# Router logits with the router weights held stationary in four column groups, summed by a 0/1 product

## The chip, the cores and the metric

The kernel runs on one NeuronCore of a Trainium2 chip. All times are device microseconds of that core. The number that is predicted is the median time of runs of the whole program, beside the median of the kernel before.

## What is computed

One inference step of a hybrid decoder layer: 1024 prompt tokens and 64 sample tokens, model dimension 1024. The mixers (gated MLP, forgetting attention, sparse attention, short convolution) give `mixed`; the change lies in what follows them, between the output projection and the experts.

```python
def post_block(x, mixed, w_out, ln_g, ln_b, w_router, w_gate, w_up, w_down):
    x = layer_norm(DEEPNORM_ALPHA * x + mixed @ w_out, ln_g[0], ln_b[0])
    return layer_norm(DEEPNORM_ALPHA * x + moe(x, w_router, w_gate, w_up, w_down), ln_g[1], ln_b[1])

def moe(x, w_router, w_gate, w_up, w_down):
    xt = x.reshape(-1, x.shape[-1])
    probs = jax.nn.softmax(jnp.matmul(xt, w_router, preferred_element_type=f32), axis=-1)
    ...   # best group of 4 experts, its two best experts, gate weights
    h = jax.nn.silu(jnp.einsum('nd,edf->nef', xt, w_gate)) * jnp.einsum('nd,edf->nef', xt, w_up)
    y = jnp.einsum('nef,efd->nd', h * gate.astype(h.dtype)[..., None], w_down)
```

There are 16 experts, so `xt @ w_router` is (1088 x 1024) times (1024 x 16), all in float32.

## The kernel before

The program is written engine by engine, each with its own list of instructions in fixed order, joined by semaphores. The tokens lie in nine tiles: eight of 128 rows and a last one of 64 (`TILES = 9`, `rows_of`). The model dimension is cut into eight slices of 128 (`KD = 8`).

After the mixers comes a loop over the nine tiles on TensorE. In round t it turns two slices of the mixed rows of the next tile (`turn_mix(t + 1)`, L1933), does the output projection of tile t (`mix_out(t)`, L1958, 16 products of 512 columns), and turns the normalised rows of the tile before (`turn_x1(t - 1)`, L1970, eight transposes into two banks of PSUM). Around it VectorE adds the residual and normalises (`add_residual`, `center`, `norm`), ScalarE takes the squares and the root (`deviation`), and both copy the turned rows into `x1T`: ScalarE four slices (`after_turn`, L1335), VectorE the other four (`copy_x1T`, L2577).

The router logits of tile t are made by `logits(t)` (L1918): eight products, one for each slice of the model dimension, with 128 tokens of `x1T` stationary and 16 columns of `w_r` moving, accumulated into 16 columns of PSUM bank 5. They are called at the head of `turn_mix`, so that the logits of tile t - 3 lie between two projections in rounds 3 to 7 (tiles 0 to 4). Tiles 5, 6 and 7 come in one piece behind the last projection, then the last tile is turned, and its logits follow.

When all are there (`logits_done`), VectorE copies them out of PSUM (L2612) and goes through a long chain of small steps that choose two experts for each token and sort the tokens into slots. Only then does the loop over the slot tiles begin, in which the experts' weights are used. In front of L2612 VectorE prepares constants (L2601 to L2610), behind its copy of the last tile. SyncE's queue loads `w_r` (L887), then `w_out`, and stores the normalised rows, the first expert's weights being loaded behind those stores.

Of the kernel before, what the change touches and what calls it, by code (L numbers as in the profile page):

```python
# [37 lines left out]
def build(nc, x_prompt, x_sample, cache_fox_kv, cache_fox_logf, cache_nsa_kv, state_nsa_win, state_conv,  # L38
# [34 lines left out]
    with ctx:  # L73
# [204 lines left out]
        split_consts = sem("split_consts")  # L278
        ones3_zero = sem("ones3_zero")
        rows_cleared = sem("rows_cleared")  # L280
# [133 lines left out]
        fin_s = sb("fin_s", [P, 5])  # L414
        w_r = sb("w_r", [P, KD, NE])
        R_R = R_UV + 2 * TILES * P
# [20 lines left out]
        x1T_dve = sem("x1T_dve")  # L437
        x1T_act = sem("x1T_act")
        logits_done = sem("logits_done")
        rmax_ready = sem("rmax_ready")  # L440
# [207 lines left out]
        def tok0(t):  # L648
            return t * P
# [100 lines left out]
        def _(sp):  # L750
# [125 lines left out]
            for b in range(NB):  # L876
# [9 lines left out]
                       4 * NPG, 4 * NPG, fox_cache_in)  # L886
            sp.dma_start(w_r[:], w_router.rearrange("(k p) e -> p k e", p=P)).then_inc(router_in, 16)  # L887
            sp.wait_ge(so_ready, 3)
# [59 lines left out]
        def _(pool):  # L948
# [15 lines left out]
            pool.memset(fox_shift, 0.0).then_inc(split_consts, 1)  # L964
            pool.memset(ones3[:], 0.0).then_inc(ones3_zero, 1)
            pool.wait_ge(ones3_zero, 1)
            for p in range(2):
# [10 lines left out]
            pool.memset(lf_new[:], 1.0).then_inc(pool_step, 1)  # L978
            pool.wait_ge(pool_step, 9)

# [31 lines left out]
            pool.memset(ws_s[:], 0.0).then_inc(pool_step, 1)  # L1012
            pool.wait_ge(pool_step, 10)
            pool.wait_ge(ws_masked, 1)
# [79 lines left out]
        def _(act):  # L1094
# [236 lines left out]
            def after_turn(t):  # L1331
# [4 lines left out]
                               psum[6][:].rearrange("p (k n) -> p k n", k=4)[:, :, 0:n]).then_inc(x1T_act, 1)  # L1336

            act.wait_ge(ys_ready, 1)
            for t in range(TILES + 1):
                if t < TILES:  # L1340
                    deviation(t)
                if t >= 1:
                    after_turn(t - 1)
            act.wait_ge(rmax_ready, 1)
            pv = probs[:].rearrange("p t e -> p (t e)")
# [74 lines left out]
        def _(pe):  # L1420
# [489 lines left out]

            def logits(t):
                n = rows_of[t]
                if t == 0:
                    pe.wait_ge(router_in, 16)
                pe.wait_ge(x1T_dve, t + 1)
                pe.wait_ge(x1T_act, t + 1)
                for k in range(KD):
                    ins = nc.tensor.matmul(psum[5][0:n, 2 * P + t * NE:2 * P + (t + 1) * NE], x1T[:, k, tok0(t):tok0(t) + n],  # L1918
                                           w_r[:, k, :], start=(k == 0), stop=(k == KD - 1))
                if t == TILES - 1:  # L1920
                    ins.then_inc(logits_done, 1)

            def turn_mix(t):
                n = rows_of[t]
                if t == 0:
                    pe.wait_ge(kt_act, len(units) // 2)
                    pe.wait_ge(kt_dve, len(units) // 2)
                else:
                    pe.wait_ge(mix_dve, t)
                if t >= 4:  # L1930
                    logits(t - 4)
                for k in range(2):
                    ins = nc.tensor.transpose(psum[4][:, k * P:k * P + n], uv[0:n, t, k * P:(k + 1) * P], ident[0:n, 0:n])  # L1933
                ins.then_inc(mix_turned, 1)
# [39 lines left out]
            turn_mix(0)  # L1974
            for t in range(TILES):
                if t + 1 < TILES:
                    turn_mix(t + 1)
                mix_out(t)
                if t >= 1:
                    turn_x1(t - 1)  # L1980
            for t in range(TILES - 4, TILES - 1):
                logits(t)
            turn_x1(TILES - 1)
            logits(TILES - 1)


# [79 lines left out]
        def _(dve):  # L2066
# [311 lines left out]
            def sample_masks():  # L2378

                dve.wait_ge(masks_ready, 11)  # L2380
                nc.vector.tensor_scalar(new_m[:], same[:], -NEG, NEG, ALU.mult, ALU.add)
                link(nc.vector.tensor_reduce(left_f[:], same[:].rearrange("p (b t) -> p t b", b=NB), AX.X, ALU.add))
                nc.vector.tensor_scalar(left_m[:], left_f[:], NEG, None, ALU.mult)
                nc.vector.tensor_copy(spread_bf[:], spread[:])
                link(nc.vector.tensor_reduce(head_m[:], ident[:].rearrange("p (b h t) -> p h b t", b=4, h=H), AX.XY, ALU.add))
                dve.wait_ge(lf_ready, 2)
                for g in range(2):
                    v = lf_new[:, g, :].rearrange("p (b h t) -> p b h t", b=4, h=H)
                    for b in range(4):
                        nc.vector.tensor_tensor(v[:, b], v[:, b], lf[0:NS, :, NT:NT + 1].to_broadcast([NS, H, TN]), ALU.mult)  # L2390
# [219 lines left out]
            link(V.memset(probs[:], 0.0))  # L2610
            dve.wait_ge(logits_done, 1)
            link(V.tensor_copy(probs[:, 0:NT, :], psum[5][:, 2 * P:2 * P + NT * NE].rearrange("p (t e) -> p t e", t=NT)))  # L2612
# [216 lines left out]
```

## Time and profile before

| what | value |
|---|---|
| median of 3 runs | 1202.98 us (1201.7 to 1204.54) |
| profiled execution, first to last instruction | 1197.8 us |
| TensorE busy | 1117.2 us, 93% |
| VectorE, ScalarE, GpSimd busy | 491.9, 412.4, 134.1 us |
| mean granted clock of TensorE | 0.952 of full speed |

The profiled execution has no time of its own beside its span; the median of the runs is 5.2 us above that span, which is what lies around the first and the last instruction. TensorE's 93% is a mean over stages: within the loop over the nine tiles it is busy all the time, in the choice of experts behind it hardly at all.

### The profile page before, as it was taken

What the parts mean: (1) busy time and instruction counts of PE and PEld (TensorE: products, weight loads), DVE (VectorE), ACT (ScalarE), POOL (GpSimd) and SP (SyncE); (2) the same over time, 40 slices, a digit from 0 to 9 for tenths busy, and PEclk for the clock granted to TensorE, in tenths of its full rate; (3) what the DMA queues carried; (4) which work ended last, traced back from release to release, by engine and by line L of the source; (5) the groups of instructions that cost most, each with busy time, mean ns of one, the idle gap of its engine ahead of it and who ended that gap; (6) DMA issues with size and microseconds to landing.
All of it is one profiled execution on the core that took longest, in us unless ns stands there. A gap on an engine that the chain in (4) does not pass through costs nothing.

```text
span 1197.8 us, 15007 instructions
## 1 busy us (share of the span) xinstructions
PE 1117.2 (93%) x4726; PEld 599.6 (50%) x4727; DVE 491.9 (41%) x1009; ACT 412.4 (34%) x761; POOL 134.1 (11%) x201
## 2 busy tenths in 40 slices
PE   8999999999999979999999799999489999999991
PEld 7646755444555434445555445555444444444440
DVE  2112434346544442342235313334612656565664
ACT  0101333447222144443433101111023565656563
POOL 4100000000000010000000000000002334343432
PEclk9999999999999879999999889999579999999996
DMA  8313332532110041015432635212376579888822
GB/s 251 91 36 112 101 141 71 183 128 54 71 70 1 3 75 45 28 54 19 125 87 71 202 117 175 59 48 80 126 251 213 197 261 388 297 291 271 301 100 80
DMA packets 120298, 157.90 MB, mean 132 GB/s; under 512 B 30618, under 2 KB 93402, under 8 KB 120218
## 3 DMA queue, kind: packets, MB, share of 16 engines
q1 hardware_dynamic: 92778, 103.98, 28.4%
q10 hardware_dynamic: 16416, 30.17, 7.0%
q0 software_dynamic: 11056, 23.10, 5.6%
q8 instruction: 31, 0.51, 0.2%
q14 instruction: 17, 0.14, 0.0%
HBM read 139.47 MB, written 52.73 MB: 160 GB/s over the span
## 4 chain that ended last, share of the span: by engine, by line
PE 64%; DMA 11%; DVE 7%; issue 7%; SPq 4%; ACT 3%; POOL 1%; ACTq 1%; POOLq 0%; DVEq 0%
PE psum_all L1447 19%; PE psum_all L1958 10%; PE psum_all L1563 8%; DMA arena<-slot_rows,partner_now 5%; PE psum_all L1518 4%; PE psum_all L1594 3%; PE psum_all L1628 3%; PE psum_all L2044 2%; DMA arena<-x_scratch,tok_now 2%; PE psum_all L1652 2%; DVE arena L2741 1%; SPq L789 1%; SPq L792 1%; PE psum_all L1620 1%; DMA arena<-in_w_out 1%
## 5 line engine op out<-in xcount | busy, mean ns | idle before, releaser
L1447 PE MATMUL psum_all<-arena 128*128 128x512 f32 (+7 forms) x800 | 232.4, 462 | 0.0
L2044 PE MATMUL psum_all<-arena 128*128 x400 | 180.0, 603 | 3.0 <-DMA arena<-in_w_exp_gate 1.4
L1447 PEld LDWEIGHTS psum_all<-arena 128*128 128x128 f32 (+1 forms) x800 | 129.4, 180 | 89.4 <-issue 63.2
L1958 PE MATMUL psum_all<-arena 128*128 128x512 f32 (+1 forms) x288 | 121.2, 604 | 0.2 <-DMA arena<-in_w_out 0.2
L2044 PEld LDWEIGHTS psum_all<-arena 128*128 128x128 f32 x400 | 75.4, 194 | 90.3 <-issue 90.2
L1117 ACT ACTIVATE psum_all<-psum_all,neg_max 128x128 f32<-128x128 f32 (+7 forms) x96 | 65.7, 684 | 136.6 <-DVE neg_max L2176 136.2
L1563 PE MATMUL psum_all<-arena 128*128 128x512 f32 (+1 forms) x288 | 100.5, 504 | 0.0
L2032 PE MATMUL psum_all<-arena 128*128 x200 | 90.4, 594 | 1.1 <-ACT arena L1392 1.1
L1958 PEld LDWEIGHTS psum_all<-arena 128*128 128x128 f32 (+1 forms) x288 | 51.3, 188 | 63.9 <-issue 63.2
L1563 PEld LDWEIGHTS psum_all<-arena 128*128 128x128 f32 x288 | 48.0, 196 | 49.1 <-issue 48.7
L2176 DVE TENSOR_REDUCE neg_max<-psum_all 128x1 f32<-128x128 f32 (+7 forms) x96 | 65.1, 719 | 1.7
L1518 PE MATMUL psum_all<-arena 64*128 64x512 f32 (+3 forms) x288 | 61.5, 510 | 3.2 <-ACT psum_all L1117 3.2
L1156 ACT COPY arena<-psum_all 128x512 f32<-128x512 f32 (+7 forms) x42 | 19.3, 464 | 120.5 <-PE psum_all L1447 120.5
L1245 ACT ACTIVATE arena<-psum_all 128x1024 f32<-128x1024 f32 (+1 forms) x36 | 34.3, 953 | 67.9 <-PE psum_all L1601 39.3
L1026 POOL COPY tok_now<-slot_tok 128x1 int32 (+1 forms) x27 | 5.2, 193 | 464.1 <-DVE slot_tok L2707 420.4
L1327 ACT ACTIVATE psum_all<-arena,ln_s 128x1024 f32<-128x1024 f32 (+1 forms) x9 | 10.1, 1119 | 131.9 <-DVE ln_s L2546 131.9
L2032 PEld LDWEIGHTS psum_all<-arena 128*128 128x128 f32 x200 | 36.0, 190 | 37.8 <-issue 37.8
L2166 DVE TENSOR_TENSOR psum_all<-psum_all,causal_m 128x256 f32<-128x256 f32 x48 | 20.6, 430 | 80.7 <-PE psum_all L1518 67.7
L1021 POOL MEMSET arena<- 128x4096 bf16 x1 | 3.5, 3516 | 388.6 <-DMA out<-arena 388.6
L2536 DVE SCALAR_TENSOR_TENSOR arena<-arena,psum_all 128x1024 f32<-128x1024 f32 x8 | 9.8, 1222 | 89.0 <-PE psum_all L1958 89.0
L1365 ACT COPY arena<-psum_all 128x512 f32<-128x512 f32 x24 | 14.1, 586 | 89.3 <-DVE fin_s L2748 80.6
L1518 PEld LDWEIGHTS psum_all<-arena 64*128 64x128 f32 x288 | 27.8, 190 | 26.6 <-issue 20.2
(414 smaller groups left out, 1487.2 us busy)
## 6 DMA issues: line engine op xcount, KB each, us to landing
slot_rows<-slot_rows ACTq DMA_DIRECT2D x8, 2048.0 KB, 8.7
arena<-in_w_exp_gate SPq DMA_DIRECT2D x16, 1024.0 KB, 8.4
arena<-in_w_exp_up SPq DMA_DIRECT2D x16, 1024.0 KB, 11.7
arena<-in_w_exp_down SPq DMA_DIRECT2D x16, 1024.0 KB, 14.3
slot_rows<-arena ACTq DMA_DIRECT2D x24, 512.0 KB, 6.1
arena<-in_x_prompt SPq DMA_DIRECT2D x16, 512.0 KB, 4.2
arena<-in_w_in SPq DMA_DIRECT2D x2, 2048.0 KB, 11.4
arena<-in_cache_nsa_kv SPq DMA_DIRECT2D x64, 64.0 KB, 1.8
```

Source lines behind the costliest of these rows:

```text
L1117: nc.scalar.activation(v, v, ACT.Exp, bias=neg_max[:, col:col + 1], accum_out=row_sum[:, col:col + 1]).then_inc(st_summed, 1)
L1245: nc.scalar.activation(PW[:, u % 3].rearrange("p b n -> p (b n)")[:, 0:w], banks(2 * (u % 2), 2)[:, 0:w], ACT.Exp).then_inc(w_exp, 1)
L1447: ins = nc.tensor.matmul(row_bank(j)[p0:p0 + n, 0:cn], xT[:, k, tok0(t):tok0(t) + n], wv[:, k, c0:c0 + cn], start=(k == 0), stop=(k == KD ...
L1518: ins = nc.tensor.matmul(S[p][:, lo[p]:c1], q, k, start=True, stop=(kind == "nsa"), skip_group_check=True, tile_position=(DH * p, 0))
L1563: ins = nc.tensor.matmul(d_bank(i)[:, 0:cn], wv[:, k, part * P:(part + 1) * P], xT[:, k, c0:c0 + cn], start=(k == 0), stop=(k == KD - 1))
L1594: nc.tensor.matmul(S[:].rearrange("p (h n) -> p h n", h=H), nsaT_k[half(p), ks], nsaT_q[half(p), :, c * P:(c + 1) * P], start=True, stop=F ...
L1628: ins = nc.tensor.matmul(O[half(p), 0:2 * P].rearrange("d (i q) -> d i q", i=2), v, ph[:, p], start=(kt == 0 and b == 0), stop=False, skip ...
L1652: ins = nc.tensor.matmul(dst[:, 0:n], cmp_w1[:, c, l, :], units[:, c, r, u0:u0 + n], start=(l == 0), stop=(l == CMP_LEN // 2 - 1))
L1958: ins = nc.tensor.matmul(psum[2 * (t % 2) + i][p0:p0 + n, :], lhs, wo[:, k, i * 512:(i + 1) * 512], start=(k == 0), stop=(k == KD - 1), ti ...
L2032: ins = nc.tensor.matmul(psum[2 + half][:], h_T[:, f, :], arena[:, bass.ds(w_at + (KD * 2 * F + f * D + half * 512), 512)], start=(f == 0) ...
L2044: ins = nc.tensor.matmul(psum[0][:], xT_slot[:, k, :], arena[:, bass.ds(w_at + k * 2 * F, 2 * F)], start=(k == 0), stop=(k == KD - 1))
L2176: nc.vector.tensor_reduce(neg_max[:, cols[x]:cols[x] + 1], S[:, x, firsts[x] * P:n * P], AX.X, ALU.max, negate=True).then_inc(st_max, 1)
```

## The change

The roles in the product are swapped. `partial_logits(t)` holds a 128 x 32 piece of `w_r` stationary (16 experts and 16 columns of zeros) and lets the tokens of the tile move, 128 columns. Four slices of the model dimension go to four column groups of the array (`tile_position=(0, 32 * g)`), each with an output of 32 partitions, and the second four slices add to them. What stands in PSUM is then, for each token, four partial sums of each logit, with experts along the partitions. ScalarE copies that block to SBUF (`copy_parts(t)`), and `logits(t)` is one product of it with `part_sum`, a 128 x 16 matrix of zeros and ones, which adds the four groups and turns the result back to tokens along the partitions. `w_r` and the copied blocks lie in the memory of `ws_T`, whose first use is over by then; VectorE makes `part_sum` and the columns of zeros among the masks of the sample group, and the load of `w_r` waits for that. One semaphore is saved elsewhere by using `pool_step` for the clearing of `ones3`.

```diff
+        logit_parts = ws_T[:, 0:2, :]
+        w_r = ws_T[:, 2:4, :].rearrange("p a (k e) -> p (a k) e", e=32)
+        part_sum = sb("part_sum", [P, NE])
...
-            sp.dma_start(w_r[:], w_router.rearrange("(k p) e -> p k e", p=P)).then_inc(router_in, 16)
+            sp.wait_ge(s_masks, 8 * NPG + 1)
+            sp.dma_start(w_r[:, :, 0:NE], w_router.rearrange("(k p) e -> p k e", p=P)).then_inc(router_in, 16)
...
+            def copy_parts(t):
+
+                n = rows_of[t]
+                act.wait_ge(logits_done, 2 * t + 1)
+                if t >= 2:
+                    act.wait_ge(logits_done, 2 * (t - 2) + 2)
+                nc.scalar.copy(logit_parts[:, t % 2, 0:n], psum[5][:, (t % 2) * P:(t % 2) * P + n]
+                               ).then_inc(parts_copied, 1)
...
             for t in range(TILES + 1):
+                if t >= 3:
+                    copy_parts(t - 3)
+                if t == TILES:
+                    copy_parts(t - 2)
                 if t < TILES:
                     deviation(t)
                 if t >= 1:
                     after_turn(t - 1)
+            copy_parts(TILES - 1)
...
-            def logits(t):
+            def partial_logits(t):
+
                 n = rows_of[t]
                 if t == 0:
                     pe.wait_ge(router_in, 16)
+                if t >= 2:
+                    pe.wait_ge(parts_copied, t - 1)
                 pe.wait_ge(x1T_dve, t + 1)
                 pe.wait_ge(x1T_act, t + 1)
-                for k in range(KD):
-                    ins = nc.tensor.matmul(psum[5][0:n, 2 * P + t * NE:2 * P + (t + 1) * NE], x1T[:, k, tok0(t):tok0(t) + n],
-                                           w_r[:, k, :], start=(k == 0), stop=(k == KD - 1))
-                if t == TILES - 1:
-                    ins.then_inc(logits_done, 1)
+                S = psum[5][:, (t % 2) * P:(t % 2) * P + n]
+                for i in range(KD // 4):
+                    for g in range(4):
+                        ins = nc.tensor.matmul(S[32 * g:32 * g + 32, :], w_r[:, 4 * i + g, :],
+                                               x1T[:, 4 * i + g, tok0(t):tok0(t) + n], start=(i == 0),
+                                               stop=(i == KD // 4 - 1), tile_position=(0, 32 * g), skip_group_check=True)
+                ins.then_inc(logits_done, 1)
+
+            def logits(t):
+
+                n = rows_of[t]
+                pe.wait_ge(parts_copied, t + 1)
+                ins = nc.tensor.matmul(psum[5][0:n, 2 * P + t * NE:2 * P + (t + 1) * NE], logit_parts[:, t % 2, 0:n],
+                                       part_sum[:], start=True, stop=True, skip_group_check=True)
+                ins.then_inc(logits_done, 1)
...
             turn_mix(0)
             for t in range(TILES):
+                if t >= 4:
+                    logits(t - 4)
+                if t >= 3:
+                    partial_logits(t - 3)
                 if t + 1 < TILES:
                     turn_mix(t + 1)
...
-            for t in range(TILES - 4, TILES - 1):
-                logits(t)
-            turn_x1(TILES - 1)
+            for t in range(TILES - 3, TILES):
+                logits(t - 1)
+                if t == TILES - 1:
+                    turn_x1(t)
+                partial_logits(t)
             logits(TILES - 1)
...
+                nc.vector.tensor_reduce(part_sum[:], ident[:].rearrange("p (g e) -> p e g", g=4)[:, 0:NE, :], AX.X, ALU.add)
+                nc.vector.memset(w_r[:, :, NE:32], 0.0).then_inc(s_masks, 1)
...
-            dve.wait_ge(logits_done, 1)
+            dve.wait_ge(logits_done, 2 * TILES)
```

On TensorE, between two projections inside the loop, before the change (L1970 turns the normalised rows, L1918 is `logits`, L1933 turns the mixed rows, L1958 is the projection):

```order
L1970 MATMUL psum_all<-ident,arena 128x128 [waits x1T_act,x1T_dve,normed]
L1970 MATMUL psum_all<-ident,arena 128x128 x7
L1918 MATMUL psum_all<-w_r,arena 128x16 [waits x1T_act,x1T_dve,mix_dve]
L1918 MATMUL psum_all<-w_r,arena 128x16 x7
L1933 MATMUL psum_all<-ident,arena 128x128 x2
L1958 MATMUL psum_all<-arena 128x512 [waits std_ready,mix_dve]
```

The same place with the change (L1998 turns the normalised rows, L1949 is the new `logits`, L1940 is `partial_logits`, L1961 turns the mixed rows; `ws_T` is the memory that holds `w_r` and the copied blocks):

```order
L1998 MATMUL psum_all<-ident,arena 128x128 [waits x1T_act,x1T_dve,normed]
L1998 MATMUL psum_all<-ident,arena 128x128 x7
L1949 MATMUL psum_all<-part_sum,ws_T 128x16 [waits parts_copied]
L1940 MATMUL psum_all<-arena,ws_T 32x128 [waits x1T_act,x1T_dve,parts_copied]
L1940 MATMUL psum_all<-arena,ws_T 32x128 x7
L1961 MATMUL psum_all<-ident,arena 128x128 [waits mix_dve]
```

Eight products of 16 moving columns have become one of 16, for the tile before, and eight of 128 into 32 partitions each.

On TensorE behind the last projection (64 rows), before the change:

```order
L1958 MATMUL psum_all<-arena 64x512 x16
L1970 MATMUL psum_all<-ident,arena 128x128 x8
L1918 MATMUL psum_all<-w_r,arena 128x16 x24
L1970 MATMUL psum_all<-ident,arena 128x64 x8
L1918 MATMUL psum_all<-w_r,arena 64x16 x8
L1988 MATMUL psum_all<-arena 128x160
```

The same place with the change:

```order
L1986 MATMUL psum_all<-arena 64x512 x16
L1998 MATMUL psum_all<-ident,arena 128x128 x8
L1949 MATMUL psum_all<-part_sum,ws_T 128x16
L1940 MATMUL psum_all<-arena,ws_T 32x128 x8
L1949 MATMUL psum_all<-part_sum,ws_T 128x16
L1940 MATMUL psum_all<-arena,ws_T 32x128 x8
L1949 MATMUL psum_all<-part_sum,ws_T 128x16
L1998 MATMUL psum_all<-ident,arena 128x64 x8
L1940 MATMUL psum_all<-arena,ws_T 32x64 x8
L1949 MATMUL psum_all<-part_sum,ws_T 64x16
L2022 MATMUL psum_all<-arena 128x160
```

The 24 products of tiles 5 to 7 have become two sets of partial products (tiles 6 and 7; that of tile 5 lies ahead of the last projection) with the summing products of tiles 5, 6 and 7 around them.

On ScalarE at the end of the loop, before the change (L1327 and L1329 are `deviation` of the last tile, L1335 `after_turn`, L1346 the exponential of the router):

```order
L1327 ACTIVATE psum_all,ln_s<-arena,ln_s 64x1024 [waits mean_ready]
L1329 ACTIVATE ln_s<-ln_s,lnc 64x1 [waits act_step]
L1335 COPY arena<-psum_all 128x4x128 [waits x1_turned]
L1335 COPY arena<-psum_all 128x4x64 [waits x1_turned]
L1346 ACT_TABLE_LOAD
L1346 ACTIVATE arena<-arena 128x144 [waits rmax_ready]
```

The same place with the change (L1347 is `copy_parts`, the other lines answer to the ones before):

```order
L1347 COPY ws_T<-psum_all 128x128 [waits logits_done]
L1330 ACTIVATE psum_all,ln_s<-arena,ln_s 64x1024 [waits mean_ready]
L1332 ACTIVATE ln_s<-ln_s,lnc 64x1 [waits act_step]
L1338 COPY arena<-psum_all 128x4x128 [waits x1_turned]
L1347 COPY ws_T<-psum_all 128x128 [waits logits_done] x2
L1338 COPY arena<-psum_all 128x4x64 [waits x1_turned]
L1347 COPY ws_T<-psum_all 128x64 [waits logits_done]
L1363 ACT_TABLE_LOAD
L1363 ACTIVATE arena<-arena 128x144 [waits rmax_ready]
```

The copy for tile 5 stands ahead of the last tile's squares; those for tiles 6 and 7 stand behind its root and behind `after_turn` of tile 7.

## Rows read from the trace of the kernel before

**Rows 1.** The page's head.
```profile
span 1197.8 us, 15007 instructions
```

**Rows 2.** The chain that ended last: start us, us, what; rounds 1 to 8.
```profile
708.46 13.74 PE psum_all L1958 x32
723.29 13.73 PE psum_all L1958 x32
...
739.86 13.73 PE psum_all L1958 x32
...
820.93 7.02 PE psum_all L1958 x32
828.97 5.74 PE psum_all L1918 x48
```

**Rows 3.** Timeline of TensorE between two projections: start us, us, line, form, count.
```profile
736.86 1.04 PE L1970 MATMUL psum_all<-ident,arena 128*128 128x128 f32 x8
...
737.74 1.86 PE L1918 MATMUL psum_all<-w_r,arena 128*128 128x16 f32 x16
...
739.44 0.41 PE L1933 MATMUL psum_all<-ident,arena 128*128 128x128 f32 x2
```

**Rows 4.** Timeline of TensorE, sample group's products with values in four column groups.
```profile
639.97 1.93 PE L1865 MATMUL psum_all<-arena 128*32 128x256 f32 x32
641.84 1.06 PE L1770 MATMUL psum_all<-ident,arena 128*64 128x128 f32 x8
...
646.89 0.65 PE L1865 MATMUL psum_all<-arena 128*32 128x64 f32 x32
647.47 1.06 PE L1770 MATMUL psum_all<-ident,arena 128*64 128x128 f32 x8
```

**Rows 5.** Timeline of TensorE, products in two column groups between transposes.
```profile
672.17 1.04 PE L1770 MATMUL psum_all<-ident,arena 128*128 128x128 f32 x8
673.14 1.05 PE L1779 MATMUL psum_all<-arena,foxS_q 128*32 128x512 f32 x4
674.12 1.09 PE L1770 MATMUL psum_all<-ident,arena 128*128 128x128 f32 x8
```

**Rows 6.** Timeline of three engines behind the last projection, [idle before <- releaser].
```profile
831.29 0.56 ACT L1335 COPY arena<-psum_all 128x512 f32<-128x512 f32 x1
...
831.92 1.28 DVE L2563 SCALAR_TENSOR_TENSOR arena<-arena,ln_s 64x1024 f32<-64x1024 f32 x1
...
834.64 1.11 PE L1970 MATMUL psum_all<-ident,arena 64*128 64x64 f32 x8
...
835.79 0.43 DVE L2577 COPY arena<-psum_all 128x256 f32<-128x256 f32 x1 [2.60 <-PE psum_all L1970]
...
836.18 1.28 ACT L1346 ACT_TABLE_LOAD   x1
...
836.31 1.86 PE L1918 MATMUL psum_all<-w_r,arena 128*64 128x16 f32 x16 [0.55 <-DVE arena L2577]
...
838.20 0.18 DVE L2610 MEMSET arena<- 128x144 f32 x1
838.41 0.29 DVE L2612 COPY arena<-psum_all 128x128 f32<-128x128 f32 x1
...
839.62 0.32 ACT L1346 ACTIVATE arena<-arena 128x144 f32<-128x144 f32 x1 [2.15 <-DVE arena L2615]
```

**Rows 7.** Groups by line and form, ScalarE: count, busy us, mean ns, idle.
```profile
L1156 ACT COPY arena<-psum_all 64x128 f32<-64x128 f32 x2 | 0.5, 257 | 0.0
```

**Rows 8.** Stretches: us, TensorE busy (count), granted clock, DMA share, GB/s.
```profile
833.00:834.00 1.00, 1.00 (x10) 0.80 0.00 0
873.00:878.00 5.00, 4.33 (x5) 0.50 0.91 271
...
888.00:892.00 4.00, 3.34 (x5) 0.57 1.08 379
```

**Rows 9.** Timeline of VectorE, first step behind the sample group's masks.
```profile
607.17 0.70 DVE L2357 TENSOR_TENSOR psum_all<-psum_all,far_T 128x512 f32<-128x512 f32 x1 [0.90 <-PE psum_all L1601]
```

More of the change, by code:

```diff
@@ L278, in build @@
         split_consts = sem("split_consts")
-        ones3_zero = sem("ones3_zero")
         rows_cleared = sem("rows_cleared")
@@ L414, in build @@
         fin_s = sb("fin_s", [P, 5])
-        w_r = sb("w_r", [P, KD, NE])
+        logit_parts = ws_T[:, 0:2, :]
+        w_r = ws_T[:, 2:4, :].rearrange("p a (k e) -> p (a k) e", e=32)
+        part_sum = sb("part_sum", [P, NE])
         R_R = R_UV + 2 * TILES * P
@@ L438, in build @@
         x1T_act = sem("x1T_act")
+        parts_copied = sem("parts_copied")
         logits_done = sem("logits_done")
@@ L964, in _ @@
             pool.memset(fox_shift, 0.0).then_inc(split_consts, 1)
-            pool.memset(ones3[:], 0.0).then_inc(ones3_zero, 1)
-            pool.wait_ge(ones3_zero, 1)
+            pool.memset(ones3[:], 0.0).then_inc(pool_step, 1)
+            pool.wait_ge(pool_step, 5)
             for p in range(2):
@@ L978, in _ @@
             pool.memset(lf_new[:], 1.0).then_inc(pool_step, 1)
-            pool.wait_ge(pool_step, 9)
+            pool.wait_ge(pool_step, 10)
             pool.affine_select(out=cmp_m[:], in_=cmp_m[:], compare_op=ALU.is_ge, fill=NEG, base=1 - CMP_LEN,
@@ L1012, in _ @@
             pool.memset(ws_s[:], 0.0).then_inc(pool_step, 1)
-            pool.wait_ge(pool_step, 10)
+            pool.wait_ge(pool_step, 11)
             pool.wait_ge(ws_masked, 1)
@@ L1929, in turn_mix @@
                     pe.wait_ge(mix_dve, t)
-                if t >= 4:
-                    logits(t - 4)
                 for k in range(2):
```

## The prediction

> **What bounds the kernel now.** The page's head gives the span, 1197.8 us [rows 1]; the median of the runs, 1202.98 us, is 5.2 us above it, and I add those 5.2 us to every span. I then read the chain of work that ended last. Around the change it is TensorE and nothing else: the projections follow each other [rows 2]. Their starts are the first thing to look at. From 708.46 to 723.29 us is 14.83 us, a round without logits. From 723.29 to 739.86 us is 16.57 us, a round with them. So eight products of 16 columns cost 1.74 us, and they cost it in full, because in this loop TensorE waits for nobody. The timeline says the same from inside: logits begin at 737.74 us and the next work at 739.44 us, 1.70 us later [rows 3]. Five rounds (tiles 0 to 4) pay this, 8.70 us; tiles 5 to 7 are paid in one piece of 5.74 us behind the last projection [rows 2], the last tile by itself at the end [rows 6].
>
> Behind the last projection the chain is less simple, and the timeline of three engines has to be read side by side [rows 6]. The last tile is turned at 834.64 us. VectorE had its rows normalised at 833.20 us (831.92 + 1.28), so for 1.44 us the turning waits only for TensorE, which is still at the logits of tiles 5 to 7. After the turning VectorE copies (835.79 us) and then makes constants until 838.38 us (838.20 + 0.18); it reads the logits at 838.41 us. The last tile's logits run from 836.31 to 838.17 us. VectorE's constants end 0.2 us later, so the logits of the last tile are already hidden, and the start of the router chain hangs on the moment at which the last tile is turned, not on how long its logits take.
>
> **The partial products.** The trace before has the same construction at another place, and I take the price there: products with 128 rows and 32 stationary columns, one after the other in four column groups, 16 products (32 records) at a time [rows 4]. With 256 moving columns the next work starts 1.87 us later (639.97 to 641.84), with 64 columns 0.58 us later (646.89 to 647.47). 1.29 us of difference are 192 columns in each of four rounds of four products, or 1.68 ns for a column in a round; what is left without columns is 0.58 - 4 x 64 x 0.00168 = 0.15 us. Four products side by side thus take what one would. The change has two rounds of 128 columns: 2 x 128 x 0.00168 = 0.43 us, and 0.15 us for going back to full width. Going in costs something too: eight transposes in front of a narrow product take 0.97 us (672.17 to 673.14) [rows 5], in front of a wide one 0.88 us (736.86 to 737.74) [rows 3], and the difference, 0.09 us, I round up to 0.12. Partial products of a tile: 0.43 + 0.27 = **0.70 us**. Lower bound 0.58 (no price for going in). Upper bound: the pairs of [rows 5] show for certain two groups at once, four records of 512 columns in 0.98 us; if only two groups ran at a time, 128 columns would need four rounds, 4 x 0.215 = 0.86, and 1.13 us with the changes of width. I take 0.70, because the rows with four groups are nearest in shape.
>
> **The summing product** is one of the eight that `logits` had: 16 columns over 128 stationary tokens. Sixteen records take 1.70 us, so two take **0.21 us**. It lies behind transposes of the same width. It waits for ScalarE's copy, which was asked for a whole round earlier; nothing waits in the loop. The copy itself has 128 columns: a copy of that length takes 0.26 us [rows 7]; ScalarE then waits for the next projection anyway, so I cost it at nothing inside the loop.
>
> **The loop.** By the end of the last projection the kernel before has paid 5 x 1.74 = 8.70 us. The changed one has paid six sets of partial products (tiles 0 to 5) and five sums: 6 x 0.70 + 5 x 0.21 = 5.25 us. The last projection ends **3.45 us** earlier (4.17 at the lower bound, 0.87 with two groups at a time).
>
> **The end of the loop.** I count in times of the trace before and subtract the 3.45 us afterwards. ScalarE does the last tile's root and `after_turn` of tile 7, which ends at 831.85 us [rows 6]. Only then come its copies for tiles 6 and 7. First copy 831.89 to 832.15. From a copy's end to TensorE's next product pass 0.09 us (835.79 + 0.43 to 836.31). The sum for tile 6 and the partial products of tile 7 follow: 832.24 + 0.21 + 0.12 + 0.43 = 833.00, and the 0.15 us of above until the last column is in PSUM. Second copy 833.15 to 833.41, sum for tile 7 from 833.50 to 833.71. The last tile, normalised since 833.20, is turned at 833.72 instead of 834.64 us: **0.92 us** earlier. This is where the change adds waits: TensorE waits twice for ScalarE, and what stands behind is the turning of the last tile, for which VectorE and ScalarE wait. The clock was granted at full speed, 2.4 GHz, up to 833 us and fell to 1.2 GHz within the next microsecond, with TensorE at logits [rows 8]; if it falls before the partial products of tile 7 they take 0.43 us more, and 0.49 us are left. Behind the turning VectorE's copy and constants take what they did (835.79 to 838.41 us, 2.6 us). In that time fit the partial products of 64 columns (0.09 + 0.12 + 0.22 + 0.15), a copy (0.26) and a sum (0.09 + 0.21 + 0.15), about 1.3 us from the end of VectorE's copy at 836.22, against 2.2 us until the logits are read. ScalarE's load of the exponential's table moves behind the last copy; it had 2.15 us to spare [rows 6] and loses about 0.9 of them to the last copy and its wait.
>
> **What costs nothing.** VectorE's two new steps, over 64 and 128 elements of a partition, stand among the sample masks. The next step there has 512 elements, takes 0.70 us and waits 0.90 us for TensorE before it [rows 9]; the new ones, at less than 0.7 us together, hide in that wait, and would cost those 0.7 us at most without it. SyncE's load of `w_r` keeps its place, its packets and its size; its new wait is for those steps, which are long done.
>
> **After the loop.** The choice of experts, the gathers and the weights of the experts hang on the logits and on the normalised last tile, so they move as one. The first expert's weights are asked for behind the last tile's store, 3.45 us earlier, and have the whole router chain to arrive. The sum is 3.45 + 0.92 = 4.37 us, of the profiled execution's 1197.8 + 5.2: **1198.6 us**.
>
> **What could move the rest.** The first expert tiles begin at half clock: 873 to 878 us at 1.2 GHz, and again half clock around 888 to 892 us [rows 8]. A mean of 0.57 over 4 us is 3.4 us at half clock, which cost 1.7 us. An earlier start may meet one such stretch less or one more: 1.7 us either way, which I put into the range and not into the sum.
>
> **Rivals.**
> *The column groups do not run side by side.* Then a tile's partial products are eight in series, 8 x 0.215 + 0.27 = 1.99 us, with the sum 2.20 us against 1.74. The loop ends 6 x 1.99 + 5 x 0.21 - 8.70 = 4.29 us later, and the partial products of tile 7 push the turning of the last tile from 833.72 to 835.01, 0.37 us behind the 834.64 of before: 1202.98 + 4.66 = 1207.6 us, slower. It decides from 1.28 us for a tile's partial products on. A rule of the Trainium skill speaks for it: "TensorE: Matmul & The Clock Gate", Part 3, The mechanism, says that the load of weights overlaps with running products only when they use different groups of rows, and here all four use all rows. But 32 records of 256 columns in 1.87 us [rows 4] would be 16 x 256 x 0.00168 = 6.9 us in series. Chance 5%.
> *Two groups at a time.* 0.87 us from the loop and 0.49 from its end: 1201.6 us, no change that can be told. For it: the pairs [rows 5]; against it: [rows 4]. Chance 8%.
> *The end of the loop gives nothing.* If the two exchanges with ScalarE take 0.92 us more than I count, the turning is no earlier than before, and 3.45 us remain: 1199.5 us. It is inside the range of the likeliest.
> *The rest does not move as one*: the weights of the second to fourth experts, asked for while the first gathers run, or the half clock, take back more than 2 us: about 1201.5 us. Against it: nothing there is tied to a fixed time. Chance 7%.
>
> **Numbers.** The forecast has 80%: 1198.6 us, its own range 1196.9 to 1200.3 (1.7 us either way). 0.2% of 1203 us, 2.4 us, is about what a measurement can tell from no change; the runs of before differ by 2.8 us among themselves. Low end: 4.17 + 0.92 + 1.7 = 6.8 us, 1196.2; high end: two groups at a time, 1201.6. Faster 0.80 (the forecast), same 0.14, slower 0.06 (series, and a bad rest).
>
> **What would show it.** Projections that start 14.83 + 0.91 = 15.7 us apart in rounds 4 to 7; about 0.7 us from the first partial product to the next work; the last tile turned about 4.4 us earlier, at 830.2 us; VectorE reading the logits at 834.0 us. It is wrong if the records of partial products are 0.1 us or more apart, if TensorE waits for ScalarE in the loop, or if the router chain starts 4.4 us earlier and the end does not follow.

## The result: 0.49% faster, and the profile after

| | this kernel | kernel before |
|---|---|---|
| median | 1196.86 us (1187.97 to 1200.47, 18 runs) | 1201.94 us (1193.6 to 1206.65, 18 runs) |
| span of the profiled execution | 1185.9 us (time 1187.97 us) | 1197.8 us |

The ratio is 0.9951, with an interval of 0.9935 to 0.9967: faster by 0.49%, or 5.9 us (4.0 to 7.8); the two medians themselves lie 5.08 us apart. The forecast was 1198.6 us, and 4.37 us of gain. The profiled execution happens to be the fastest of the 18. Its span is 11.9 us shorter than that of [rows 1], more than twice what the medians differ by, so the two spans must not simply be subtracted. The head of the page and its line of TensorE's granted clock in 40 equal slices:

```profile
span 1185.9 us, 15059 instructions
...
PEclk9999999999999879999999889999579999999996
```

The loop is where the change can be read without doubt. First the chain of work that ended last, start and duration, for the rounds of [rows 2]:

```profile
703.65 13.74 PE psum_all L1986 x32
718.48 13.74 PE psum_all L1986 x32
734.03 13.73 PE psum_all L1986 x32
749.71 13.73 PE psum_all L1986 x32
765.39 13.74 PE psum_all L1986 x32
...
812.16 7.04 PE psum_all L1986 x32
```

A round without logits still takes 14.83 us (703.65 to 718.48). A round with them takes 15.68 us (749.71 to 765.39) instead of 16.57. The timeline of TensorE between two projections, beside [rows 3]; columns are start, duration, line, form and count:

```profile
732.05 1.04 PE L1998 MATMUL psum_all<-ident,arena 128*128 128x128 f32 x8
733.01 0.65 PE L1940 MATMUL psum_all<-arena,ws_T 128*32 128x128 f32 x16
733.59 0.44 PE L1961 MATMUL psum_all<-ident,arena 128*128 128x128 f32 x2
...
763.28 1.04 PE L1998 MATMUL psum_all<-ident,arena 128*128 128x128 f32 x8
764.16 0.29 PE L1949 MATMUL psum_all<-part_sum,ws_T 128*128 128x16 f32 x2
764.38 0.64 PE L1940 MATMUL psum_all<-arena,ws_T 128*32 128x128 f32 x16
764.95 0.44 PE L1961 MATMUL psum_all<-ident,arena 128*128 128x128 f32 x2
765.23 13.90 PE L1986 MATMUL psum_all<-arena 128*128 128x512 f32 x32
```

Durations overlap by what the pipeline holds, so starts are read. The sum takes 0.22 us (764.16 to 764.38), the partial products 0.57 us (764.38 to 764.95), and no row carries a wait. The first set of all, in round 3, stands directly behind transposes (733.01); there the eight transposes take 0.96 us instead of 0.88, the price of going into 32 columns. Behind a sum (all later sets) it is not to be seen.

Behind the last projection, beside [rows 6], the timeline of TensorE, ScalarE and VectorE, [idle before <- releaser]:

```profile
819.11 1.09 PE L1998 MATMUL psum_all<-ident,arena 128*128 128x128 f32 x8
...
822.99 0.26 ACT L1347 COPY ws_T<-psum_all 128x128 f32<-128x128 f32 x1
...
823.15 1.28 DVE L2599 SCALAR_TENSOR_TENSOR arena<-arena,ln_s 64x1024 f32<-64x1024 f32 x1
...
823.30 0.39 PE L1949 MATMUL psum_all<-part_sum,ws_T 128*128 128x16 f32 x2 [2.39 <-ACT ws_T L1347]
...
823.62 0.65 PE L1940 MATMUL psum_all<-arena,ws_T 128*32 128x128 f32 x16
824.34 0.27 ACT L1347 COPY ws_T<-psum_all 128x128 f32<-128x128 f32 x1 [1.09 <-PE psum_all L1940]
...
824.65 0.47 PE L1949 MATMUL psum_all<-part_sum,ws_T 128*128 128x16 f32 x2 [0.39 <-ACT ws_T L1347]
...
825.06 1.11 PE L1998 MATMUL psum_all<-ident,arena 64*128 64x64 f32 x8
...
828.61 0.18 DVE L2646 MEMSET arena<- 128x144 f32 x1
828.83 0.29 DVE L2648 COPY arena<-psum_all 128x128 f32<-128x128 f32 x1
```

Where TensorE used to run through 48 records of logits, it now makes the small sets and waits: 2.39 us for ScalarE's copy of tile 6, 0.39 us for that of tile 7. The last tile's rows are normalised at 824.43 us (823.15 + 1.28) and turned at 825.06. From there on nothing is new in these two traces: the reading of the logits follows 3.77 us behind the turning in both (838.41 - 834.64 and 828.83 - 825.06), still directly behind VectorE's constants, and the first product of the choice of experts starts 12.90 us behind the turning in both (847.54 - 834.64 and 837.96 - 825.06). The clock of this stretch, columns as in [rows 8]:

```profile
823.00:824.00 1.00, 0.70 (x18) 1.00 0.00 0
824.00:825.00 1.00, 0.61 (x14) 0.92 0.00 0
825.00:826.00 1.00, 1.00 (x9) 0.50 0.48 106
```

The clock fell from 2.4 to 1.2 GHz at the very end of the new work, in the sum of tile 7 (0.41 us from its start to the turning), not inside the partial products of tile 7.

### The profile page after: what moved, and what is told of

Same layout as the page of the kernel before. It is cut to its first block, busy times and chain, and to the rows that moved or that the text cites. A ratio compares the mean times of both kernels' runs of the same rounds, so it can differ in the third digit from the quotient of the medians.

```text
span 1185.9 us, 15059 instructions
## 1 busy us (share of the span) xinstructions
PE 1104.0 (93%) x4744; PEld 586.8 (49%) x4745; DVE 491.1 (41%) x1011; ACT 414.6 (35%) x770; POOL 133.7 (11%) x201
## 4 chain that ended last, share of the span: by engine, by line
PE 64%; DMA 11%; DVE 8%; issue 6%; ACT 4%; SPq 3%; POOL 1%; ACTq 1%; POOLq 0%; DVEq 0%
PE psum_all L1464 18%; PE psum_all L1986 10%; PE psum_all L1580 8%; DMA arena<-slot_rows,partner_now 7%; PE psum_all L1535 5%; PE psum_all L1611 3%; PE psum_all L1645 3%; PE psum_all L2078 2%; PE psum_all L1669 2%; PE psum_all L1608 2%; PE psum_all L1637 1%; DVE arena L2777 1%; SPq L791 1%; SPq L794 1%; DMA arena<-in_w_out 1%
```

## The experiments

Three theories were open. **A**: the gain is 4 to 5 us and lies in the loop and its end, as worked out ahead; the rest of the 11.9 us is a difference between executions. **B**: something of the setup (the place of `w_r`, the new wait of SyncE's queue, the saved semaphore) moves work ahead of the loop and brings part of the gain. **C**: the column groups do not run side by side, or only in pairs, and the gain comes from elsewhere. The changed kernel once more, the setup alone and the two that turn the last tile first share one set of runs of the kernel before (1207.12 us), the other three a second set (1203.14 us), so kernels of different sets are compared by ratio. At the end of the section a table collects the times of all traces.

**The changed kernel once more**, without an edit.

> The changed kernel once more, unaltered, for a second profile of it and for the others of this group to stand beside. Two theories. A: the change is worth what TensorE saves between the start of the second projection and the turning of the last tile, 4.77 us (3.96 in the loop, 0.81 behind it); the other 7.1 us by which the first profile of the changed kernel was shorter than that of the kernel before lie in stages that the change does not touch, and are differences between executions. Then this profile has the same loop (108.6 us from the start of the second projection to the start of the last, within 0.1) but its first projection starts anywhere between 686 and 693 us and the stretch from the turning of the last tile to the end is anywhere between 360 and 364 us; ratio to the kernel before 0.996. B: the change also moves the stages around it. Then the first projection starts near 687 us again, the rest takes 361 us again, and the ratio is 0.992 or less.

Measured: 1200.53 us against 1207.12, ratio 0.9947 (0.9923 to 0.9971), the same gain as at first. The span is 1198.4 us, where the first profile of the same program had 1185.9. The two parts of this difference lie ahead of the loop and behind it. The first projection starts at 695.89 instead of 687.21 us, and from the reading of the logits to the end pass 360.69 instead of 357.07 us, while the loop takes 108.61 and 108.60. So 12 us of difference between two profiles need no change of the program at all. The spread is wider than theory A had expected: 695.89 lies outside its 686 to 693 us, and the 364.24 us from the turning to the end just outside its 360 to 364. Theory B had asked for a start near 687 us again and a ratio of 0.992 or less; neither came.

**The setup alone.** `w_r` in its new place with 32 columns, the wait, `part_sum`, the zeros and the merged semaphore; the logits are eight products as before.

```diff
-            def partial_logits(t):
+            def logits(t):
...
+                for k in range(KD):
+                    ins = nc.tensor.matmul(psum[5][0:n, 2 * P + t * NE:2 * P + (t + 1) * NE], x1T[:, k, tok0(t):tok0(t) + n],
+                                           w_r[:, k, 0:NE], start=(k == 0), stop=(k == KD - 1))
```

> Only the part around the products: w_r in the memory of ws_T with 32 columns a slice, the new wait ahead of its load, VectorE's two steps, the merged semaphore; the logits are made by the eight products of the kernel before. Theory A (the gain is TensorE's in the loop and behind it): no change, ratio 0.998 to 1.002, rounds with logits 16.57 us apart as before. Theory B (some of the gain comes from this part): ratio 0.999 or less by about 1 us or more, the first projection earlier than in the kernel before.

Measured: 1206.29 us, ratio 0.9989 (0.9961 to 1.0016), which includes no change, but by itself also a gain of up to 4.7 us; 0.9989 lies where both theories had put it. The trace speaks against B: the loop takes 112.56 us, to the hundredth what it took before, and the first projection starts at 699.20 us, later and not earlier than in the kernel before (691.50), though such a start differs by 8.7 us between two traces of one program. So the setup gives nothing in the loop; that it gives nothing elsewhere is not shown by the times alone. The trace gave something else. TensorE's timeline behind the last projection:

```profile
835.10 1.09 PE L1982 MATMUL psum_all<-ident,arena 128*128 128x128 f32 x8
836.03 6.34 PE L1930 MATMUL psum_all<-ws_T,arena 128*128 128x16 f32 x48
842.31 1.11 PE L1982 MATMUL psum_all<-ident,arena 64*128 64x64 f32 x8
```

The 48 records of tiles 5 to 7, for which 5.74 us stood in the chain of [rows 2] (5.83 us by the timeline, 828.81 to 834.64), took 6.28 us here, start to start. So the kernel before was profiled once more itself.

**The kernel before once more**, without an edit, one execution.

> The kernel before once more, for a second profile of it. If the differences outside the loop are between executions, its loop takes 112.56 us from the second to the last projection again, within 0.1, while the start of the first projection and the stretch behind the turning of the last tile differ from the first profile of the same kernel by a few us. If they belong to the change, they are as in the first profile (691.5 and 363.2 us) within 0.5 us.

Measured: 1198.98 us, span 1197.2, loop 112.57 us. The first projection starts at 693.93 us (691.50 in the first profile), and from the turning of the last tile to the end pass 360.19 us (363.16): the stages outside the loop differ by 2 to 3 us between executions of one program, as expected. TensorE's timeline behind the last projection:

```profile
830.42 6.66 PE L1918 MATMUL psum_all<-w_r,arena 128*128 128x16 f32 x48
837.01 1.11 PE L1970 MATMUL psum_all<-ident,arena 64*128 64x64 f32 x8
```

And its stretches of one microsecond: TensorE busy (instructions), granted clock.

```profile
833.00:834.00 1.00, 1.00 (x11) 1.00 0.00 0
834.00:835.00 1.00, 1.00 (x8) 0.69 0.00 0
835.00:836.00 1.00, 1.00 (x6) 0.50 0.00 0
```

Here is what the one trace of before had hidden. From start to start, a record of 16 columns over 128 stationary columns takes 0.112 us at 2.4 GHz and 0.213 us at 1.2 GHz in this trace and in the first (a stretch counts more, 11 and 6, because a record that lies across its edge counts in both), and the clock falls while they run. In the trace that the forecast used it fell in their last microsecond [rows 8]; here it fell some two and a half microseconds ahead of their end, and the last tile was turned 0.75 us later after the last projection (14.53 us from its start instead of 13.78).

**All eight slices in one column group.** The same 16 records, one after the other in the same 32 columns; the indices of the slices and the `stop` mark follow in the lines left out, and `part_sum` keeps the first group alone.

```diff
-                for i in range(KD // 4):
-                    for g in range(4):
+                for i in range(KD // 1):
+                    for g in range(1):
...
-                nc.vector.tensor_reduce(part_sum[:], ident[:].rearrange("p (g e) -> p e g", g=4)[:, 0:NE, :], AX.X, ALU.add)
+                nc.vector.tensor_reduce(part_sum[:], ident[:, 0:32].rearrange("p (g e) -> p e g", g=1)[:, 0:NE, :], AX.X, ALU.add)
```

> The changed kernel with all eight slices in the first column group, one after the other, added up in 32 partitions; the matrix of zeros and ones keeps the first group alone. The copies, the sums, the waits and their order stay. If the gain is that four groups run side by side, a tile's partial products now take eight times 0.215 us and 0.14 for the change of width, 1.86 us instead of 0.57; the rounds in the loop are 16.97 us apart instead of 15.68, the loop from the second to the last projection takes 108.6 + 6 x 1.29 = 116.3 us (112.6 in the kernel before), the last tile is turned another 1.29 us later, and the kernel is slower than the one before by about 4 us, ratio 1.003. Rival: the gain is that the swap loads 32 columns of weights instead of 128 for each product, whatever the group; then the partial products stay under 0.9 us and the kernel stays faster than the one before.

**Two groups at a time**, with `KD // 2`, `range(2)` and the first two groups in `part_sum`, in the same lines.

> The changed kernel with two column groups, four slices in each. Side by side by the number of groups: four rounds of 0.215 us and 0.14, 1.00 us for a tile's partial products, rounds 16.11 us apart, the loop 111.2 us, the last tile turned 0.43 us later behind it: about 1.7 to 2 us faster than the kernel before. Rival (two groups already reach what four do, some other limit being met): 0.57 us as with four.

Measured, in one group: 1206.93 us against 1203.14, ratio 1.0027 (1.001 to 1.0045), slower than the kernel before by 3.8 us between the medians; the stages of the table below give 3.4 (133.87 - 130.51). In two: 1198.60 us, ratio 0.9955 (0.9939 to 0.9972). TensorE's timeline in the loop, first with one group:

```profile
774.61 1.94 PE L1940 MATMUL psum_all<-arena,ws_T 128*32 128x128 f32 x16
776.47 0.44 PE L1961 MATMUL psum_all<-ident,arena 128*128 128x128 f32 x2
```

Then with two:

```profile
759.59 1.07 PE L1940 MATMUL psum_all<-arena,ws_T 128*32 128x128 f32 x16
760.59 0.44 PE L1961 MATMUL psum_all<-ident,arena 128*128 128x128 f32 x2
```

The same 16 records take 1.86 us in one group, 1.00 in two and 0.57 in four. With 0.215 us for 128 columns, the price that was read from [rows 4], these are 8, 4 and 2 rounds and 0.14 us over each time (1.72 + 0.14, 0.86 + 0.14, 0.43 + 0.14). Theory C falls: four groups run side by side in full. So does the rival that the narrower loads alone bring the gain: with the same 32 columns in one group, a tile's partial products cost 1.86 us, more than the 1.70 of the old products. The loops, 116.35 and 111.15 us, are what these prices give. The medians do not resolve all of it: by them two groups are as good as four (0.9955 beside 0.9951), and their gain of at least 3.4 us is more than the 1.7 to 2 us that were expected and the 2.7 us that the stages of their one trace show against before. What makes up this difference stays open, and that four groups beat two rests on the traces alone; the trace of two groups was of the slowest of its 10 runs, 1205.44 us.

The Trainium skill, "TensorE: Matmul & The Clock Gate", Part 3, The mechanism, states that the load of weights overlaps with running products only when their groups of rows differ; the same section also lets a load be pulled ahead into a background weight buffer. The first sentence taken alone would have had the series win, and no run here agrees with that. Four groups that all use the same 128 rows take 0.57 us for 16 records with 16 loads, and even in one group the loads leave nothing beyond the columns and 0.14 us. Which buffer a load goes to, no run here shows.

**The last tile turned first.** TensorE turns the last tile ahead of the sum of tile 7, so that this sum's wait for ScalarE no longer stands before the turning.

```diff
-            for t in range(TILES - 3, TILES):
+            for t in range(TILES - 3, TILES - 1):
                 logits(t - 1)
-                if t == TILES - 1:
-                    turn_x1(t)
                 partial_logits(t)
+            turn_x1(TILES - 1)
+            logits(TILES - 2)
+            partial_logits(TILES - 1)
             logits(TILES - 1)
```

> The changed kernel with the last tile turned ahead of the sum for tile 7 instead of behind it. In the profile the last tile is normalised at 824.43 us, TensorE has the partial products of tile 7 done at about 824.2 and turns the last tile only at 825.06, having waited 0.39 us for ScalarE's copy and made the sum. If the router chain hangs on the turning of the last tile, the logits are read 0.5 to 0.6 us earlier, counted from the end of the last projection (9.7 us there, then 9.1 to 9.2). Rival: the chain hangs on the last sum; then nothing is gained, since that sum moves by less. In total 0.05%, below what a comparison of runs can show.

Measured: 1199.63 us, ratio 0.9937 (0.9915 to 0.996), beside 0.9947 (0.9923 to 0.9971) of the changed kernel in the same set; they cannot be told apart. The timeline:

```profile
829.12 1.09 PE L1998 MATMUL psum_all<-ident,arena 128*128 128x128 f32 x8
...
834.50 1.11 PE L1998 MATMUL psum_all<-ident,arena 64*128 64x64 f32 x8 [0.21 <-DVE arena L2600]
...
838.05 0.18 DVE L2647 MEMSET arena<- 128x144 f32 x1
838.26 0.29 DVE L2649 COPY arena<-psum_all 128x128 f32<-128x128 f32 x1
```

The turning now waits for VectorE's normalised rows, as it should. It starts 5.38 us behind the turning of tile 7 (834.50 - 829.12) instead of 5.95 (825.06 - 819.11), and the logits are read 0.58 us earlier by the same measure (9.14 instead of 9.72 us), still directly behind VectorE's last constant. Against the second trace of the changed kernel, in which the clock fell only during the turning of the last tile and the reading came 9.42 us behind the turning of tile 7, it is 0.28 us.

**And VectorE's constants first.** Five of the nine constants, in addition, go ahead of VectorE's copy of the last tile, with a wait that keeps them behind the normalisation.

```diff
-            copy_x1T(TILES - 1)
...
+            dve.wait_ge(normed, TILES)
             dve.wait_ge(masks_ready, 13)
             link(V.tensor_copy(iota_f[:], iota_i[:]))
...
+            copy_x1T(TILES - 1)
```

> As the one before, and five of VectorE's nine constants (1.4 us) made while it waits for the last tile to be turned. If VectorE's constants are what stands between the turning and the reading of the logits, the reading moves from 9.7 us behind the end of the last projection to about 8.4, and is then released by the last sum on TensorE instead of VectorE's own constants: 1.3 us gained. Rival: the five steps delay VectorE's copy of the turned tile by more than they free, and less than 0.6 us are gained. Ratio to the kernel before 0.995.

Measured: 1198.5 us, ratio 0.9936 (0.9914 to 0.9958). The timeline:

```profile
832.17 1.09 PE L1998 MATMUL psum_all<-ident,arena 128*128 128x128 f32 x8
...
838.42 0.42 DVE L2635 TENSOR_TENSOR arena<-arena 128x256 f32<-128x256 f32 x1
...
838.88 0.42 DVE L2614 COPY arena<-psum_all 128x256 f32<-128x256 f32 x1
...
840.38 0.40 PE L1949 MATMUL psum_all<-part_sum,ws_T 128*64 128x16 f32 x2 [0.32 <-ACT ws_T L1347]
840.88 0.29 DVE L2650 COPY arena<-psum_all 128x128 f32<-128x128 f32 x1 [0.76 <-PE psum_all L1949]
```

Now the reading waits for TensorE's last sum, 0.76 us, and comes 8.71 us behind the turning of tile 7. So the constants were indeed the last to end; taken away, they uncover the new path of partial products, copy and sum. The gain is 1.0 us against the changed kernel's first trace and 0.7 against its second, instead of the 1.3 expected: the five constants end only at 838.84 us, and VectorE's copy of the turned tile starts 1.34 us behind the turning (838.88 - 837.54) instead of 1.14. It is visible in the stages, and too small for the medians: 0.9936 is the best ratio of all, and not distinguishable from 0.9947.

The times of all traces, in us, from the starts of projections 2 and 9, of the last tile's turning, and of VectorE's reading of the logits:

| trace | loop (2nd to 9th projection) | 9th projection to turning | 2nd projection to reading | reading to end |
|---|---|---|---|---|
| before | 112.56 | 13.78 | 130.11 | 359.39 |
| before once more | 112.57 | 14.53 | 130.87 | 356.42 |
| setup alone | 112.56 | 14.23 | 130.55 | 359.73 |
| changed | 108.60 | 12.97 | 125.34 | 357.07 |
| changed once more | 108.61 | 12.89 | 125.05 | 360.69 |
| turned first | 108.61 | 12.39 | 124.76 | 359.14 |
| and constants first | 108.60 | 12.39 | 124.33 | 357.72 |
| one group | 116.35 | 14.15 | 133.87 | 360.8 |
| two groups | 111.15 | 13.28 | 127.8 | 361.54 |

From the second projection to the reading the three kernels with the old products take 130.51 us in the mean, the changed one 125.20: 5.3 us, which lies in both intervals of the changed kernel. That is 3.96 us in the loop, 1.25 from the last projection to the turning and 0.1 behind it. Theory A holds, a little above its 4 to 5 us, and nothing of the measured gain is left over for theory B. Behind the reading the same program varies by 3 to 3.6 us between two traces, so what an edit might do there can't be read from single traces.

## Why the prediction missed by 1.7 us

The median lies 1.74 us below the forecast, 0.04 us below the low end of its own range (1196.9) and above the outer bound of 1196.2. Of the 1.74 us, 1.04 are no matter of the change: the kernel before had a median of 1201.94 us in the shared runs instead of the 1202.98 from which the forecast counted. The rest is a gain larger than the forecast's 4.37 us, by 0.7 us between the medians (5.08) and by 0.9 in the stages (5.3). Two terms of the sum were sized too small: the loop, put at 3.45 us, gave 3.96, and its end, put at 0.92, gave 1.25. Step by step:

**What bounds it** held. TensorE was the chain in the loop, the 1.74 us of a round with logits were paid in full, and the reading of the logits moved with the turning of the last tile.

**The partial products** were mis-sized: 0.57 us instead of 0.70. The price of columns and the 0.15 us for going back were right (0.14 in three variants). The 0.12 us for going in was not: it was read from transposes in front of narrow products, and here a sum stands in front in all sets but the first. So the lower bound of 0.58 us, without this price, was the right one. Of the 0.13 us a small part comes back behind: the two transposes that follow (L1961) take 0.28 us in such a round and 0.22 us without (718.09 to 718.31). **The summing product** took 0.22 us for a forecast of 0.21. **The loop** thus gave 3.96 us (112.56 - 108.60) instead of 3.45.

**The end of the loop** failed as a step, though its mechanism ran as written: with the two exchanges, the new sequence took 12.97 us from the start of the last projection, and 12.86 were forecast (833.72 - 820.86, the start by the timeline). That this fits so closely is in part luck: the first copy began 0.13 us sooner than forecast and a sum followed a copy within 0.05 us instead of 0.09, while the two sums took 0.32 and 0.41 us instead of 0.21. The error lies on the other side of the subtraction. The 0.92 us were counted from one execution of before, in which the removed records met the lower clock only at their end. In three traces with these records the turning came 13.78, 14.53 and 14.23 us behind the last projection's start, 14.18 in the mean; the changed kernel has 12.93. The gain is 1.25 us in the mean, 0.8 to 1.6 by pairs; against the forecast's own trace it would have been 0.81, or 0.11 less than the 0.92. The forecast asked what the clock would do to the new work (0.49 instead of 0.92) and not what it did to the old. [Rows 6] can mislead here: the last tile's 16 records took only 1.86 us at half clock, as long as 16 in the loop at full clock, but their stationary part has 64 columns, half of the 128 in the records of tiles 5 to 7.

**What costs nothing** held as far as the runs tell: the setup alone is within 0.9961 to 1.0016. VectorE's two new steps hide in the wait that follows them, as written: they take 0.27 and 0.17 us, and the wait of [rows 9] is 0.65 us instead of 0.90.

```profile
600.18 0.27 DVE L2420 TENSOR_REDUCE part_sum<-ident 128x16 f32<-128x64 f32 x1
600.42 0.17 DVE L2421 MEMSET ws_T<- 128x128 f32 x1
...
601.98 0.70 DVE L2391 TENSOR_TENSOR psum_all<-psum_all,far_T 128x512 f32<-128x512 f32 x1 [0.65 <-PE psum_all L1618]
```

ScalarE's load of the table lost 1.1 of its 2.15 us (about 0.9 were said); the exponential behind it now waits 1.07 us.

**After the loop** the choice of experts moved as one, 12.90 us from turning to its first product in the first traces of both kernels (12.67 in the second trace of the changed one, where the clock fell only during the turning). Whether the experts' part followed can be told only within its variation from trace to trace. The marks given for the turning and the reading, 830.2 and 834.0 us, were not met as absolute times (825.06 and 828.83), since this execution was ahead by several microseconds before the loop began; the distances between marks are what could be compared.

**The 5.2 us around the span** were wrong: 1200.49 - 1198.4 = 2.1 us in the second trace of the changed kernel, and 1187.97 - 1185.9 = 2.1 us in the first. The forecast compared a median with a span of another execution. It did not enter the gain, only the stated composition of the absolute time.

**The rivals.** Series and pairs are refuted for this kernel by 0.57 us, and as conditions their partial products were priced nearly rightly: 1.99 us was given for series and 1.86 measured, 1.13 for pairs and 1.00 measured, both off by the same 0.13 us. Their totals came out better than priced: 3.8 us slower instead of 4.7 for series, and for pairs a gain of at least 3.4 us by the runs where 1.4 was given. "The end gives nothing" fell with the turning at 12.9 us. That the rest takes back more than 2 us is not seen: from the reading to the end pass 358.9 us in the mean with the change and 358.5 with the old products, but single traces vary by more than 2 us there.

## What to carry to other kernels

Price what an edit removes as carefully as what it adds: where a removed row lies over a fall of the clock, its duration in one trace is one draw, and a second execution of the unchanged kernel is worth more than a second decimal. A small product with many weights and few columns pays for the lower clock almost in full (0.112 us a record against 0.213). Swapping the roles, so that the many tokens move and four column groups share the array, halved the cost of a round (0.85 us instead of 1.74, the sum included); the swap without the groups made the program 0.27% slower. And where two spans differ by more than the medians, compare stages between marks that both programs have, here from projection to projection.

## What the runs showed of the hardware

The price of a set of products in column groups was the same sum in three variants, 0.215 us for each round of 128 columns and 0.14 us once, whether one, two or four groups were in use. Going from full width to 32 columns cost 0.09 us directly behind transposes and nothing visible behind a product of 16 columns.

The fall of the clock is not tied to a place in the program: in three traces with 48 records of logits of the same form they took 5.83 us (828.81 to 834.64), 6.59 (830.42 to 837.01) and 6.28. Two executions of one program differ by 8.7 us before the loop begins (687.21 and 695.89), and by 3.6 us behind it, with the loop itself equal to 0.01 us.
